# Attention's first products after the convolution without a barrier, their weights prepared in the second mix buffer

### What is the reference?

```python
h, gb, gc, cq, ckv, kr = jnp.split(u @ w_in, splits, axis=-1)
conv_in = gc * h
q = jnp.einsum('bsr,rhd->bshd', rms_norm(cq, g_q), w_uq)
q_rope = apply_rope(q[..., QK_NOPE_DIM:], cos[:, None, :], sin[:, None, :])
latent = rms_norm(ckv, g_kv)
...
y = conv_w[0] * full[:, 0:s]          # full: two rows of prefix, then conv_in
for k in range(1, CONV_WIDTH):
    y = y + conv_w[k] * full[:, k:k + s]
conv_out = gb * y
...
k_nope = jnp.einsum('bsr,rhd->bshd', latent, w_uk)
v = jnp.einsum('bsr,rhd->bshd', latent, w_uv)
sc = (q_nope . k_nope + q_rope . k_rope) * SM_SCALE   # causal mask, softmax, times v
```

### What does the change do?

The weights for keys, queries and values of the first pair of heads, the rotary tables and the mask are loaded and split during the convolution, into parts of `mix_attn` that the projection has done with. The stage's end between input and attention is left out; attention waits on the convolution's own semaphores instead. The first items are q, k, k, q and five value tiles in other banks; three value tiles move into the first two steps of the loop. The copies of the rotary keys of the first tokens go from VectorE to GpSimd, and those on ScalarE stand between the items.

```diff
 # input stage, SyncE
                 for j in range(2, 2 * NC):
                     load_conv(j)
+                    if j == 4:
+                        sp.wait_ge(projected, NT)
+                        first.load(sp, io)
+                        first.load_v(sp, io, 0)
+                    if j == 14:
+                        first.load_v(sp, io, 1)
+                        first.load_trig(sp, io)
 # input stage, ScalarE; VectorE has first.split_lo at the same place
+        FIRST_AT = {2: 0, 3: 1, 4: 2, 5: 3, 7: 4}
+                    if n in FIRST_AT:
+                        first.split_hi(act, FIRST_AT[n])
 # input stage, GpSimd
+                pool.wait_ge(projected, NT)
+                first.fill_mask(pool)
+class FirstHeads:
...
+    def load(self, sp, io):
+        uq_d = io["w_uq"][0].rearrange("(k p) h d -> p k h d", p=P)
+        sp.dma_start(self.uk_raw, io["w_uk"][0].rearrange("(k p) h d -> p k (h d)", p=P)[:, :, 0:P]).then_inc(self.qk_in, 16)
+        for j in range(2):
+            for dst, src in ROTARY_COLUMNS:
+                sp.dma_start(self.uq_raw[j][:, :, dst], uq_d[:, :, j, src]).then_inc(self.qk_in, 16)
+    def load_v(self, sp, io, k):
+        wait(sp, self.lo, 4 * k)
+        sp.dma_start(self.v_raw[:], io["w_uv"][0].rearrange("(k p) h d -> p k (h d)", p=P)[:, k]).then_inc(self.v_in[k], 16)
+    def load_trig(self, sp, io):
+        sp.wait_ge(self.lo, 3)
+        sp.dma_start(self.raw[NOPE:P], io["rope_T"]).then_inc(self.trig_in, 16)
+    def split_hi(self, act, j):
+        if j < 3:
+            act.wait_ge(self.qk_in, 16 * 7)
+            act.activation(self.parts[j][0][:, 0], self.parts[j][1], ACT.Copy).then_inc(self.hi, 1)
+        else:
+            act.wait_ge(self.v_in[j - 3], 16)
+            act.activation(self.uv[:, 0, j - 3], self.v_raw[:], ACT.Copy).then_inc(self.hi, 1)
...
 # attention
-        ITEMS_AT = {-1: [("k", 0, 0, 4), ("k", 0, 1, 5), ("q", 0, 1, 6), ("q", 1, 1, 7)]
-                    + [("v", 0, t, (0, 1, 2, 3, 4, 5, 6, 7)[t]) for t in range(NT)]}
+        ITEMS_AT = {-1: [("q", 0, 1, 6), ("k", 0, 0, 0), ("k", 0, 1, 1), ("q", 1, 1, 7)] + [("v", 0, t, 2 + t) for t in range(5)],
+                    0: [("v", 0, 5, 4)], 1: [("v", 0, 6, 5), ("v", 0, 7, 6)]}
 # attention, GpSimd
+                pool.wait_ge(proj, 1)
+                for hh in range(2):
+                    pool.tensor_copy(KT[NOPE:HD, :, hh, 1, :], krT[NOPE:HD, :, 0:512].bitcast(F32)).then_inc(const_set, 1)
 # attention, ScalarE
-                split_k(0)
-                split_q(0)
-                split_q(1)
-                act.wait_ge(uv_in, 16)
-                act.activation(uv2[:, 0], uv, ACT.Copy).then_inc(uv_hi, 1)
+                q0, k0, k1, q1, v0, v1, v2, v3, v4 = ITEMS_AT[-1]
+                item_hi(q0)
+                keys_late(0)
+                item_hi(k0)
+                keys_late(1)
+                item_hi(k1)
+                rotary_hi(q0)
+                for item in (q1, v0, v1, v2):
+                    item_hi(item)
+                rotary_hi(q1)
+                for item in (v3, v4):
+                    item_hi(item)
 # attention, TensorE
+                pe.wait_ge(*M["conv_read"])
+                pe.wait_ge(M["join"].done, 2)
                 for item in ITEMS_AT[-1]:
+                    if item == ("v", 0, 0, 2):
+                        pe.wait_ge(*M["conv_done"])
                     project(item)
 # between the two stages
                 phase_input(core, io, M)
-                core.end_stage()
         phase_prompt_attention(core, io, M)
```

More of the change, by code:

```diff
@@ L822, in phase_input @@
         stT, cwT, kept = M["stateT"], M["convT"], M["conv_kept"]
+        M["first"] = first = FirstHeads(core, ahead)
+        M["conv_read"], M["conv_done"] = (read, 2 * 3 * KC), (o_lo, 3 * KC)
+        FIRST_AT = {2: 0, 3: 1, 4: 2, 5: 3, 7: 4}
         x_d = io["x_prompt"][0].rearrange("(t p) n -> t p n", p=P)
@@ L1156, in _ @@
                         split_lo(2 * n + 3)
+                    if n in FIRST_AT:
+                        first.split_lo(dve, FIRST_AT[n])
                     k = n // 3
@@ L1183, in _, with __init__, split_lo, fill_mask @@
                 dve.wait_ge(o_lo, 3 * KC)
+class FirstHeads:
+    def __init__(self, core, ahead):
+        w = ahead["qkv_w"]
+        self.raw, self.v_raw, self.mask = ahead["qk_raw"], ahead["v_raw"], ahead["mask"]
+        self.uk = w[:, 0:2 * KV * P].rearrange("p (a k n) -> p a k n", a=2, n=P)
+        self.uq = [w[:, (2 * KV + 2 * KQ * j) * P:(2 * KV + 2 * KQ * (j + 1)) * P].rearrange("p (a k n) -> p a k n", a=2, n=P) for j in range(2)]
+        self.uv = w[:, 2 * D:4 * D].rearrange("p (a k n) -> p a k n", a=2, n=H * VD)
+        self.uk_raw = self.raw[:, 0:KV * P].rearrange("p (k n) -> p k n", n=P)
+        self.uq_raw = [self.raw[:, (KV + KQ * j) * P:(KV + KQ * (j + 1)) * P].rearrange("p (k n) -> p k n", n=P) for j in range(2)]
+        self.qk_in, self.hi, self.lo, self.trig_in, self.mask_ok = (
+            core.sem("first_" + n) for n in ("qk_in", "hi", "lo", "trig_in", "mask"))
+        self.v_in = [core.sem("first_v_in0"), core.sem("first_v_in1")]
+        self.parts = [(self.uk, self.uk_raw), (self.uq[0], self.uq_raw[0]), (self.uq[1], self.uq_raw[1])]
+    def load(self, sp, io):
[17 more added lines that the diff above has]
+            act.activation(self.uv[:, 0, j - 3], self.v_raw[:], ACT.Copy).then_inc(self.hi, 1)
+    def split_lo(self, dve, j):
+        dve.wait_ge(self.hi, j + 1)
+        if j < 3:
+            w, raw = self.parts[j]
+            dve.tensor_tensor(w[:, 1], raw, w[:, 0].bitcast(F32), ALU.subtract).then_inc(self.lo, 1)
+        else:
+            dve.tensor_tensor(self.uv[:, 1, j - 3], self.v_raw[:], self.uv[:, 0, j - 3].bitcast(F32), ALU.subtract).then_inc(self.lo, 1)
+    def fill_mask(self, pool):
+        pool.memset(self.mask[:], 0.0).then_inc(self.mask_ok, 1)
+        pool.wait_ge(self.mask_ok, 1)
+        pool.affine_select(out=self.mask[:], in_=self.mask[:], compare_op=ALU.is_ge, fill=-NEG, base=0,
+                           pattern=[[-1, P]], channel_multiplier=1).then_inc(self.mask_ok, 1)
@@ L1186, in phase_prompt_attention @@
+ROTARY_COLUMNS = ((slice(0, HD), slice(0, HD)), (slice(HD, HD + 16), slice(NOPE + 16, HD)), (slice(HD + 16, P), slice(NOPE, NOPE + 16)))
 def phase_prompt_attention(core, io, M):
@@ L1200, in phase_prompt_attention @@
         prob = sb("prob", [P, 2, SEQ])
-        with ExitStack() as early:
-            uv2 = early.enter_context(nc.sbuf_tensor("uv_hl", [P, 2, KV, H * VD], F32R))
         PT = [sb("PT_even", [P, 2, 7, P]), sb("PT_odd", [P, 2, 8, P])]
@@ L1215, in phase_prompt_attention, with uq_of, uk_of @@
         o32, o_inv = sb("o32", [P, 2 * P]), sb("o_inv", [P, 2 * P])
[L1216 to L1221, removed]
+        first = M["first"]
+        uq_raw = raw[:].rearrange("p (k n) -> p k n", n=P)
+        def uq_of(j):
+            return first.uq[j] if j < 2 else uq2[:, j % 2]
+        def uk_of(i):
+            return uk2 if i else first.uk
         uk = raw[:, 0:KV * P].rearrange("p (k n) -> p k n", n=P)
         uq_in = [sem("pa_uq_in0"), sem("pa_uq_in1")]
[L1226 to L1229, removed]
+        uk_in, const_set, const_late = (sem("pa_" + n) for n in ("uk_in", "const", "const_late"))
+        uq_hi, uq_lo, uk_hi, uk_lo, proj = (sem("pa_" + n) for n in ("uq_hi", "uq_lo", "uk_hi", "uk_lo", "proj"))
         q_hi, q_lo, k_hi, k_lo, v_out = (sem("pa_" + n) for n in ("q_hi", "q_lo", "k_hi", "k_lo", "v_out"))
@@ L1293, in _ @@
                 uk_d = io["w_uk"][0].rearrange("(k p) h d -> p k (h d)", p=P)
-                uv_d = io["w_uv"][0].rearrange("(k p) h d -> p k (h d)", p=P)
                 def load_q(j):
-                    for dst, src in ((slice(0, HD), slice(0, HD)), (slice(HD, HD + 16), slice(NOPE + 16, HD)),
-                                     (slice(HD + 16, P), slice(NOPE, NOPE + 16))):
-                        sp.dma_start(uq(j)[:, :, dst], uq_d[:, :, j, src]).then_inc(uq_in[j % 2], 16)
+                    for dst, src in ROTARY_COLUMNS:
+                        sp.dma_start(uq_raw[:, :, dst], uq_d[:, :, j, src]).then_inc(uq_in[j % 2], 16)
                 def load_k(i):
                     sp.dma_start(uk, uk_d[:, :, i * P:(i + 1) * P]).then_inc(uk_in, 16)
[L1304 to L1308, removed]
+                sp.wait_ge(proj, 1)
                 for p in range(NPAIR - 1):
[L1310 to L1313, removed]
+                    wait(sp, uq_lo, 2 * p)
                     load_k(p + 1)
-                    sp.wait_ge(uk_lo, p + 2)
+                    sp.wait_ge(uk_lo, p + 1)
                     load_q(2 * p + 2)
-                    sp.wait_ge(uq_lo, 2 * p + 3)
+                    sp.wait_ge(uq_lo, 2 * p + 1)
                     load_q(2 * p + 3)
@@ L1321, in _ @@
             def _(pool):
[L1322 to L1326, removed]
                 def rotary(item):
@@ L1359, in split_q @@
                 def split_q(j):
```

(54 more changed lines are left out.)

### What did one profiled run look like?

The page is one execution under the profiler, slowest core; times in us unless marked ns, Lnnn a source line. Parts: engine busy times, 40 slices in busy tenths (PEclk is TensorE's granted clock), DMA queues, the critical chain, the costliest instruction groups (busy, mean ns, idle before and its releaser), DMA issues.

```text
span 1745.0 us, 33624 instructions
## 1 busy us (share of the span) xinstructions
PE 1581.8 (91%) x14209; PEld 1424.7 (82%) x14209; DVE 845.2 (48%) x1444; ACT 513.8 (29%) x960; POOL 271.4 (16%) x232
## 2 busy tenths in 40 slices
PE   4689888869999888997998999999999999999993
PEld 2355455569999777786998999999999999999993
DVE  2386666656533456664257644244243343442446
ACT  1044344433311255554233311201211112112143
POOL 3014254312000022221034200000000000000035
PEclk8699899979999999998998999999999999999996
DMA  9669899442111100001521311211211211111112
GB/s 364 253 242 377 334 377 351 157 130 67 55 53 45 33 13 10 9 6 46 161 73 62 122 37 37 72 36 36 72 36 36 72 36 36 62 35 47 61 63 96
DMA packets 115562, 183.67 MB, mean 105 GB/s; under 512 B 16670, under 2 KB 85222, under 8 KB 111356
## 3 DMA queue, kind: packets, MB, share of 16 engines
q1 hardware_dynamic: 106252, 102.04, 18.0%
q0 software_dynamic: 7424, 75.52, 10.8%
q10 hardware_dynamic: 1776, 4.51, 0.7%
HBM read 172.06 MB, written 9.94 MB: 104 GB/s over the span
## 4 chain that ended last, share of the span: by engine, by line
PE 46%; DVE 4%; ACT 2%; issue 1%; DMA 0%; POOL 0%; POOLq 0%; DVEq 0%; ACTq 0%
PE ps L1962 27%; PE ps L1972 14%; PE ps L2012 4%; DVE wf_hl L2231 0%; DVE ln_y L1736 0%; DVE ln_st L1705 0%; DVE ln_st L1745 0%; PE ps L1688 0%; DVE ln_y L1700 0%; DVE ps L2212 0%; ACT ln_y L1728 0%; DVE ps L2211 0%; PE ps L1952 0%; DMA wo_raw<-in_w_o 0%; ACT L2101 0%
## 5 line engine op out<-in xcount | busy, mean ns | idle before, releaser
L1962 PE MATMUL ps<-mix_conv,wf_hl 128*128 128x384 f32 (+1 forms) x1584 | 273.8, 322 | 0.4 <-DVE mix_attn L2225 0.4
L1962 PE MATMUL ps<-mix_attn,wf_hl 128*128 128x384 f32 (+1 forms) x1584 | 271.3, 320 | 0.0
L1972 PE MATMUL ps<-hid,wd_hl 128*128 128x384 f32 (+1 forms) x1584 | 255.2, 323 | 7.2 <-DVE ln_y L1736 5.4
L1972 PEld LDWEIGHTS ps<-hid,wd_hl 128*128 128x128 f32 x1584 | 253.0, 191 | 8.3 <-DVE ln_y L1736 5.9
L1962 PEld LDWEIGHTS ps<-mix_conv,wf_hl 128*128 128x128 f32 x1584 | 255.1, 189 | 0.8 <-issue 0.7
L1962 PEld LDWEIGHTS ps<-mix_attn,wf_hl 128*128 128x128 f32 x1584 | 254.1, 188 | 0.0
L2243 DVE TENSOR_TENSOR h<-ps,gate 128x384 f32<-128x384 f32 (+1 forms) x66 | 34.0, 516 | 302.4 <-PE ps L1962 287.8
L1760 POOL TENSOR_TENSOR ln_y<-ln_y,ln_g 128x1024 f32<-128x1024 f32 (+3 forms) x18 | 42.5, 2360 | 837.0 <-ACT ln_y L1728 837.0
L2254 DVE TENSOR_TENSOR acc<-ps,acc 128x384 f32<-128x384 f32 (+1 forms) x240 | 123.4, 516 | 96.4 <-PE ps L1972 96.4
L639 DVE STREAM_TRANSPOSE rows_T<-ring 128x1024 f32<-128x1024 f32 x128 | 150.4, 1214 | 28.9 <-DMA ring<-in_cache_latent,idx 24.8
L2105 ACT ACTIVATE hid<-h 128x384 fp32r<-128x384 f32 (+1 forms) x66 | 32.4, 491 | 238.8 <-DVE h L2243 238.8
(11 more groups left out here) (339 smaller groups left out, 2358.0 us busy)
## 6 DMA issues: line engine op xcount, KB each, us to landing
ring<-in_w_ada SPq DMA_DIRECT2D x12, 2048.0 KB, 10.9
wf_raw<-in_w_gate SPq DMA_DIRECT2D x22, 512.0 KB, 3.7
wf_raw<-in_w_up SPq DMA_DIRECT2D x22, 512.0 KB, 4.8
wd_raw<-in_w_down SPq DMA_DIRECT2D x22, 512.0 KB, 5.3
wc_raw<-in_w_in SPq DMA_DIRECT2D x24, 256.0 KB, 3.1
x_nat<-in_x_prompt SPq DMA_DIRECT2D x8, 512.0 KB, 4.4
wo_raw<-in_w_o SPq DMA_DIRECT2D x8, 512.0 KB, 4.4
ln_x<-in_x_prompt SPq DMA_DIRECT2D x8, 512.0 KB
```

Source lines behind the costliest of these rows:

```text
L1962: last = pe.matmul(ps[:, bank, 0:tn], a, x, start=j == 0, stop=j == 3 * KD - 1)
L1972: last = pe.matmul(ps[:, 4 + q % 4, 0:tn], a, x, start=j == 0, stop=j == 5)
```

### How long did it take before?

| | before |
|---|---|
| median of 3 runs | 1740.9 us (1738.15 to 1746.28) |
| the profiled execution's own time | 1746.79 us |
| its span | 1745.0 us |
| TensorE (PE) busy | 1581.8 us, 91% of the span |
| VectorE (DVE) busy | 845.2 us, 48% |
| ScalarE (ACT) busy | 513.8 us, 29% |
| GpSimd (POOL) busy | 271.4 us, 16% |
| convolution matmuls (L950) | 448.3 to 587.2 us of the span |
| attention's projections (L1478) | first start 593.0 us, last start 781.9 us |

### What did the forecast say?

The prediction took TensorE to set the time at the seam between convolution and attention. Gains of 5.8 + 2.5 + 1.2 + 1.4 = 10.9 us, less about half a microsecond, gave 1730.5 us, range 1724 to 1738.

### Faster or slower?

Run time went down by 0.86%.

| | before | after |
|---|---|---|
| median of 5 runs | 1743.26 us (1738.15 to 1746.28) | 1729.46 us (1726.86 to 1732.08) |
| the profiled execution's own time | 1746.79 us | 1727.47 us |
| its span | 1745.0 us | 1725.6 us |
| start to the first product of the input projection | 371.2 us | 366.3 us |
| input projection | 77.1 us | 76.8 us |

The ratio of the times is 0.9914 (95% interval 0.9894 to 0.9934): 13.8 us faster. The two spans differ by 19.4 us, of which 10.2 us lie between the convolution's end and attention's end.

A forecast was written before the change was run, and what follows sets the result against it.

The forecast's parts named there:

- The hole: Between the last convolution matmul and the first attention product: TensorE's 5.82 us of idling goes, counted as 5.8 us.
- the barrier: At the seam: the change takes it out of TensorE's idle time; first products then need only the emptied banks.
- The low clock: First twelve attention products: 0.44 us each against 0.23 later; about 2.5 us lost to a low clock would come back.
- The two waits: Early attention products: TensorE's waits of 1.20 us for a query's low part and 1.41 us for a value copy go.
- The allowance: At the seam: about half a microsecond taken off the summed gain for entering the new block.
- The way to a slower kernel: In the convolution: ten added loads hold back its weights, TensorE stalls and loses its clock; about 1748 us, chance slower 0.04.

### Why was the prediction right, and which of its steps were not?

The forecast was 1730.5 us, 10.4 below the median of 1740.9 known then; the kernel took 1729.5, 13.8 us below the median of 1743.3 measured beside it (ratio 0.9914, 0.9894 to 0.9934). The main cause is that the weights of the first heads are loaded and split during the convolution, so that attention's first products no longer wait for them: from the convolution's end to attention's end the time fell from 230.3 to 220.1 us, 10.2 us, in both profiles of the changed kernel. Before, what ended TensorE's idle time there was the split of the key weights; after, it is the barrier of the input stage's block. The other parts of the change do not account for the 10.2 us: with the old order of the products put back, and the weights still prepared ahead, the stretch took 220.2 us; with the stage's end left out of the old kernel and nothing else, 229.7. No run takes back the early weights alone.

- The hole, TensorE's idle time between the convolution's last matmul and attention's first product: the forecast took away all of its 5.8 us. It was mis-sized: it fell to 2.15 us, so this term is 3.7. The step that failed is that "the barrier" goes and the first products run while the gating, the other engines' work on the last convolution group, still goes on. The diff takes out the explicit barrier, at the stage's end, which is worth 0.75 us by itself. The block of the input stage has one of its own at its end, and the trace names that line as what ended the hole. It made TensorE wait 1.45 us for the end of the gating and 0.69 us more. With both stages in one block the hole was gone.
- The low clock: 2.5 us at the seam were forecast to come back. Busy time did fall by 2.3 us for the same 1584 matmuls, but not as told. In one profile the granted clock was 0.69 of full speed over the first four microseconds of products, in another 1.00 behind the same hole. In windows of four microseconds the kernel before fell under 0.8 in three places (behind the hole, in the first score steps, and behind a wait for the exponentials), the changed kernel in two of them in each profile, and not in the same two. The size was about right and the place was not, which is luck.
- The two waits of 1.2 us for a query's low part and 1.4 us for a value copy: both went, 2.6 us. The forecast gave the credit to the new order; with the old order put back they stayed away. They came from ScalarE and VectorE running late behind the splits: with the weights ready, VectorE began the low parts of the keys 7.2 us earlier, counted from the first product. Of that, 1.29 us can be due to copies of the rotary keys that the change moved from VectorE to GpSimd, which no run takes back.
- What was not foreseen: 1.6 us less waiting for VectorE in the first score steps, which the new order does bring (with the old order the wait is back, 5.8 us instead of 4.2).
- The allowance of 0.5 us for entering the block had no row behind it; the block's barrier was the true cost there.
- The way to a slower kernel, loads that hold back the convolution's weights, did not come about: the convolution takes 138.9 us before and after. ScalarE's idling at its splits of the odd chunks fell from 22.0 to 18.5 us, still slack.

So the sum, 10.9 - 0.5 = 10.4 against 10.2 measured, came out because errors cancelled: the hole was over-sized by 2.1 us, of which the allowance took back 0.5, and a wait of 1.6 us was missed. That the two sums agree so closely is luck. The 3.6 us by which the medians' gain goes beyond those 10.2 us are not shown to be the change's: the stage ahead, from the start to the input projection, took 365.6 to 376.0 us, and the work behind attention 923.5 to 928.0 us, in profiles of kernels that do the same there, and the repeat of the changed kernel gained 11.6 us by its medians, with an interval (0.9900 to 0.9956) that holds 10.2.

What stays open is what taking the block's barrier away as well could give. With both stages in one block the queries made in step 2 of the score loop came 25.2 us behind the convolution's end, instead of 28.9 or 27.4, but the stretch to attention's end was only 0.9 us shorter: TensorE then waited 1.2 us more for VectorE, and it met a low clock later. One profile doesn't tell which part of that would stay.

### What carries over to other kernels?

At a seam between stages, ask what ends the hole last, and look for a second wait of the same kind behind the one that is removed: here the 5.8 us of the hole were 0.75 for the barrier that was named, 2.15 for another that stayed, and some 3 for the load and the splits. Look too at what the other engines still do when TensorE reaches a barrier: of the 2.15 us, 1.45 were their last work. Prepare the next stage's first operands in memory that the present stage has done with, on engines and queues with slack there; here it also put the helper engines ahead, and two waits 26 and 30 us past the convolution's end went. Measure such a change by its own stretch, from one matmul to another: the stretch repeated to 0.1 us where the profiled executions of the same kernel took 1727.5 and 1742.6 us.

### What did the runs show of the hardware?

An idle stretch of TensorE of some 2 us was followed by the lower clock in one execution and not in another of the same kernel: over the four microseconds behind the hole of 2.15 us the granted clock was 0.69 in one and 1.00 in the other, and behind a wait of 2.19 us 1.00 in the first and 0.68 in the other. In the kernel with one block, a stretch of four microseconds stood at 0.50, which is the lower of the two levels, 1.2 of 2.4 GHz. The Trainium skill's page "TensorE: Matmul & The Clock Gate", in Part 1 under "What's actually happening", says that the window over which TensorE's activity is watched is free-running and does not reset when a kernel starts. The two executions are in keeping with that, since the same hole had different ends; no run here shows the window itself.

The barrier at the block's end held TensorE until VectorE's last work was done: in the changed kernel that work ended 1.45 us behind TensorE's last matmul, and TensorE's next product started 0.69 us after it. With both stages in one block its next product started 1.6 us ahead of that work's end.
